# Moving the decay matrices of a Mamba-2 scan from ScalarE and per-head VectorE products to a chain of VectorE, ScalarE and GpSimd

**Trace summary.** One profiled execution on the slowest core, in us unless ns is written; L12 is line 12 of the kernel. 1 busy time (PEld: TensorE's weight loads), 2 busy tenths in 40 slices (PEclk: granted clock), 3 DMA queues, 4 the chain that ended last, 5 costly groups with the idle time before them and its releaser, 6 DMA issues.

```text
span 1428.1 us, 16575 instructions
## 1 busy us (share of the span) xinstructions
PE 1382.7 (97%) x6588; PEld 1150.2 (81%) x6588; DVE 604.5 (42%) x707; ACT 708.7 (50%) x912; POOL 585.3 (41%) x200
## 2 busy tenths in 40 slices
PE   7999999898999999999999999999999999999997
PEld 5888887787788887888888787788888888888885
DVE  3333445755433334333435747655334421433333
ACT  5444345524444435544436677557543654644442
POOL 3444342634233444444442244445443432434442
PEclk9999998999999999999999999999999999999998
DMA  8555553312455554555643544345664543555550
GB/s 326 201 176 177 177 180 115 118 60 89 157 187 196 180 177 177 196 187 177 214 168 126 216 165 177 118 150 175 234 217 168 169 158 116 188 188 197 178 177 30
DMA packets 37217, 242.16 MB, mean 170 GB/s; under 512 B 5632, under 2 KB 6176, under 8 KB 9120
## 3 DMA queue, kind: packets, MB, share of 16 engines
q1 hardware_dynamic: 35264, 234.18, 47.6%
q10 hardware_dynamic: 1888, 7.07, 1.3%
HBM read 240.16 MB, written 1.08 MB: 169 GB/s over the span
## 4 chain that ended last, share of the span: by engine, by line
PE 91%; DVE 5%; ACT 2%; issue 1%; DMA 0%; POOL 0%; POOLq 0%; SPq 0%; DVEq 0%; ACTq 0%
PE acc L310 27%; PE acc L312 27%; PE acc L311 27%; PE work L849 2%; PE work L786 1%; PE work L483 1%; DVE wlo L291 1%; PE work L1639 1%; DVE mix L2164 1%; PE work L332 1%; ACT whi L286 1%; ACT junk L344 1%; PE work L794 0%; PE work L2355 0%; PE work L2330 0%
## 5 line engine op out<-in xcount | busy, mean ns | idle before, releaser
L291 POOL TENSOR_TENSOR wlo<-raw,whi 128x2048 fp32r<-128x2048 f32 (+1 forms) x112 | 521.4, 4658 | 718.1 <-ACT whi L286 717.5
L310 PE MATMUL acc<-whi,xT_hi 128*128 128x512 f32 x1152 | 464.6, 403 | 8.6 <-DVE xT_lo L371 5.0
L286 ACT ACTIVATE whi<-raw 128x2048 fp32r<-128x2048 f32 (+1 forms) x223 | 417.5, 1885 | 91.2 <-PE acc L312 86.2
L312 PE MATMUL acc<-whi,xT_lo 128*128 128x512 f32 x1152 | 453.5, 394 | 0.0
L311 PE MATMUL acc<-wlo,xT_hi 128*128 128x512 f32 x1152 | 453.3, 393 | 0.0
L291 DVE TENSOR_TENSOR wlo<-raw,whi 128x2048 fp32r<-128x2048 f32 x111 | 291.2, 2624 | 252.0 <-ACT whi L286 247.9
L310 PEld LDWEIGHTS acc<-whi,xT_hi 128*128 128x128 f32 x1152 | 219.3, 190 | 54.7 <-issue 7.9
L312 PEld LDWEIGHTS acc<-whi,xT_lo 128*128 128x128 f32 x1152 | 218.9, 190 | 47.2
L311 PEld LDWEIGHTS acc<-wlo,xT_hi 128*128 128x128 f32 x1152 | 219.5, 191 | 42.4 <-issue 0.2
L310 PE MATMUL acc<-whi,hid_hi 128*128 128x512 f32 x352 | 137.6, 391 | 0.0
L312 PE MATMUL acc<-whi,hid_lo 128*128 128x512 f32 x352 | 137.1, 390 | 0.0
(11 more groups left out here) (357 smaller groups left out, 1333.4 us busy)
## 6 DMA issues: line engine op xcount, KB each, us to landing
raw<-in_t_ffn_up SPq DMA_DIRECT2D x87, 1024.0 KB, 4.9
raw<-in_t_m_in SPq DMA_DIRECT2D x52, 1024.0 KB, 4.9
raw<-in_t_ffn_down SPq DMA_DIRECT2D x40, 1024.0 KB, 5.0
raw<-in_t_m_os SPq DMA_DIRECT2D x8, 1024.0 KB, 4.8
raw<-in_t_xa_kv SPq DMA_DIRECT2D x8, 1024.0 KB, 5.0
raw<-in_t_ffn_down SPq DMA_DIRECT2D x8, 512.0 KB, 3.5
raw<-in_t_m_out SPq DMA_DIRECT2D x4, 1024.0 KB, 4.9
sum_rows<-row_scratch ACTq DMA_DIRECT2D x4, 1024.0 KB, 5.3
```

Of the source, the lines that this page charges most:

```text
L286: act.activation(granule(whi, u, i), granule(raw, u, i), ACT.Copy).then_inc(hi_ready, 1)
L291: eng.tensor_tensor(granule(wlo, u, i), granule(raw, u, i), granule(whi, u, i).bitcast(F32), ALU.subtract).then_inc(lo_odd if g % 2 else l ...
L310: pe.matmul(banks[t][:, 0:u.n], xhi[:, kt, tok], hi[:, j, :], start=first, stop=False)
L312: mm = pe.matmul(banks[t][:, 0:u.n], xlo[:, kt, tok], hi[:, j, :], start=False, stop=last)
```

**Timings so far.**

- time, median of 3 runs: 1432.79 us (1429.84 to 1434.25)
- the profiled execution: time, span: 1429.84 us, 1428.1 us
- busy: TensorE / ScalarE / VectorE / GpSimd: 97% / 50% / 42% / 41%
- chain that ended last: TensorE / VectorE / ScalarE: 91% / 5% / 2%
- stretch with the four groups: about 850 to 950 us of the span

**Reference program.**

```python
    la = (dt * a).reshape(b, c, l, g, k).transpose(0, 1, 3, 4, 2)
    acs = jnp.cumsum(la, axis=-1)
    seg = acs[..., :, None] - acs[..., None, :]
    causal = jnp.tril(jnp.ones((l, l), dtype=bool))
    decay = jnp.exp(jnp.where(causal, seg, -jnp.inf))
    cb = jnp.einsum('bclgn,bcsgn->bcgls', cc, bc)
    y_diag = jnp.einsum('bcgls,bcgkls,bcsgkp->bclgkp', cb, decay, x)   # x already times dt
```

**Change tried.** For each group and chunk the difference of the running sums, clipped at 0, is now made by VectorE (`differences`, one instruction for each head, with subtraction and minimum in one) in place of ScalarE's eight Relu instructions. ScalarE keeps one exponential over the 8 heads. GpSimd multiplies the whole tile by dt, and VectorE multiplies the whole tile by `cb` in one instruction, where it had eight instructions that did both. The differences of group g+1 stand in VectorE's list behind the outputs of group g. ScalarE does both chunks in one place. The product with `v` (`product_v` before) now stands behind the outputs and differences of its group. GpSimd's products stand in its list ahead of the group's weight splits. A row load now waits for the differences that read the buffer it fills.

```diff
@@ m2_scalar
         split("m2.b0", 0)
-        decays(act, 0, 0)
+        decays(act, 0)
+        row_loads(act, 2)
         split("m2.b0", 1)
-        decays(act, 0, 1)
-        row_loads(act, 2)
 
         group_state(act, 0)
         split("m2.c1", 0)
-        decays(act, 1, 0)
-        decays(act, 1, 1)
+        decays(act, 1)
         row_loads(act, 3)
...
         split("m2.v1", 1)
-        decays(act, 2, 0)
 
         evac("c1", proj[:, 0, :, :])
-        decays(act, 2, 1)
+        decays(act, 2)
         ya_round(act, 0)
...
         group_state(act, 2)
-        decays(act, 3, 0)
         split("m2.z0", 0)
-        decays(act, 3, 1)
+        decays(act, 3)
         split("m2.z0", 1)
...
-    def decays(act, g, t):
-
-        act.wait_ge(S[f"rows_loaded{g}"], 16)
-        if g:
-            act.wait_ge(S["y_diag"], 2 * (g - 1) + t + 1)
-        for h in range(HPG):
-            n = t * SSM_H + g * HPG + h
-            alink(act.activation(mix[t][:, h, :], sum_rows[g % 2][:, h, t * P:(t + 1) * P], ACT.Relu,
-                                 scale=-1.0, bias=csum[:, n:n + 1]))
-        await_own(act)
-        act.activation(flat(mix[t]), flat(mix[t]), ACT.Exp, scale=-1.0).then_inc(S["decay2"], 1)
+    def decays(act, g):
+
+        for t in range(NT):
+            act.wait_ge(S["diff2"], 2 * g + t + 1)
+            act.activation(flat(mix[t]), flat(mix[t]), ACT.Exp).then_inc(S["decay2"], 1)
@@ m2_vector
+        differences(dve, 0, 0)
+        differences(dve, 0, 1)
         split("m2.b0")
         mixes(dve, 0)
-        product_v(0)
-        outputs(dve, 0)
+
+        outputs_and_differences(dve, 0)
+        (the product with v0, as in product_v before)
         split("m2.c1")
         conv_a(dve, 0)
 
         mixes(dve, 1)
         split("m2.v1")
-        outputs(dve, 1)
+        outputs_and_differences(dve, 1)
 
         product_a(dve, 0)
         split("m2.b1")
         mixes(dve, 2)
-        product_v(1)
-        outputs(dve, 2)
+
+        outputs_and_differences(dve, 2)
+        (the product with v1)
         split("m2.z0")
         conv_a(dve, 1)
 
         mixes(dve, 3)
         split("m2.z1")
-        outputs(dve, 3)
+        outputs_and_differences(dve, 3)
...
+    def differences(dve, g, t):
+
+        dve.wait_ge(S[f"rows_loaded{g}"], 16)
+        if g:
+            dve.wait_ge(S["y_diag"], 2 * (g - 1) + t + 1)
+        for h in range(HPG):
+            n = t * SSM_H + g * HPG + h
+            df = dve.tensor_scalar(mix[t][:, h, :], sum_rows[g % 2][:, h, t * P:(t + 1) * P],
+                                   csum[:, n:n + 1], 0.0, ALU.subtract, ALU.min)
+        df.then_inc(S["diff2"], 1)
+
     def mixes(dve, g):
 
         dve.wait_ge(S["cb_ready"], NT)
         for t in range(NT):
-            dve.wait_ge(S["decay2"], 2 * g + t + 1)
-            for h in range(HPG):
-                n = t * SSM_H + g * HPG + h
-                st = dve.scalar_tensor_tensor(out=mix[t][:, h, :], in0=mix[t][:, h, :], scalar=dt_[:, n:n + 1],
-                                              in1=cb[:, SSM_G * t + g, :], op0=ALU.mult, op1=ALU.mult)
-            st.then_inc(S["mix_ready"], 1)
+            dve.wait_ge(S["decay_dt"], 2 * g + t + 1)
+            both = cb[:, SSM_G * t + g:SSM_G * t + g + 1, :].broadcast_to([P, HPG, P])
+            dve.tensor_tensor(mix[t][:, :, :], mix[t][:, :, :], both, ALU.mult).then_inc(S["mix_ready"], 1)
@@ outputs, now outputs_and_differences
         dve.tensor_tensor(x_tok[g][:, 0, :], bank(2), dx[:, 0, :], ALU.add).then_inc(S["y_ready"], 1)
+        if g < SSM_G - 1:
+            differences(dve, g + 1, 0)
         dve.wait_ge(S["y_off_done"], g + 1)
...
         dve.tensor_tensor(x_tok[g][:, 1, :], bank(2), y_off[:, :], ALU.add).then_inc(S["y_ready"], 1)
+        if g < SSM_G - 1:
+            differences(dve, g + 1, 1)
@@ m2_pool, group(g)
             pool.sem_inc(S["dx_ready"], 1)
+            for t in range(NT):
+                pool.wait_ge(S["decay2"], 2 * g + t + 1)
+                pool.tensor_tensor(mix[t][:, :, :], mix[t][:, :, :],
+                                   heads_over(dt_[:, t * SSM_H + n:t * SSM_H + n + HPG], HPG, P),
+                                   ALU.mult).then_inc(S["decay_dt"], 1)
@@ row_loads
+        act.wait_ge(S["diff2"], 2 * (g - 1))
```

More of the change, by code:

```diff
@@ L2078, in m2_vector @@
         ssm_conv(5, 12)
[L2080 to L2085, removed]
+        differences(dve, 0, 0)
+        differences(dve, 0, 1)
         split("m2.b0")
         mixes(dve, 0)
-        product_v(0)
-        outputs(dve, 0)
+        outputs_and_differences(dve, 0)
+        wait_unit_done(dve, units["m2.v0"])
+        await_read(dve, "c0")
+        for t in range(NT):
+            dve.scalar_tensor_tensor(out=proj[:, 0, t, :], in0=m2_banks("v0")[t], scalar=rstd[:, t:t + 1],
+                                     in1=proj[:, 0, t, :], op0=ALU.mult, op1=ALU.mult).then_inc(S["dve_read"], 1)
         split("m2.c1")
@@ L2100, in m2_vector @@
         mixes(dve, 2)
-        product_v(1)
-        outputs(dve, 2)
+        outputs_and_differences(dve, 2)
+        wait_unit_done(dve, units["m2.v1"])
+        await_read(dve, "c1")
+        for t in range(NT):
+            dve.scalar_tensor_tensor(out=proj[:, 0, t, :], in0=m2_banks("v1")[t], scalar=rstd[:, t:t + 1],
+                                     in1=proj[:, 0, t, :], op0=ALU.mult, op1=ALU.mult).then_inc(S["dve_read"], 1)
         split("m2.z0")
@@ L2160, in mixes, with outputs_and_differences @@
         for t in range(NT):
-            dve.wait_ge(S["decay2"], 2 * g + t + 1)
-            for h in range(HPG):
-                n = t * SSM_H + g * HPG + h
-                st = dve.scalar_tensor_tensor(out=mix[t][:, h, :], in0=mix[t][:, h, :], scalar=dt_[:, n:n + 1],
-                                              in1=cb[:, SSM_G * t + g, :], op0=ALU.mult, op1=ALU.mult)
-            st.then_inc(S["mix_ready"], 1)
-    def outputs(dve, g):
+            dve.wait_ge(S["decay_dt"], 2 * g + t + 1)
+            both = cb[:, SSM_G * t + g:SSM_G * t + g + 1, :].broadcast_to([P, HPG, P])
+            dve.tensor_tensor(mix[t][:, :, :], mix[t][:, :, :], both, ALU.mult).then_inc(S["mix_ready"], 1)
+    def outputs_and_differences(dve, g):
         per_head = "p (h c) -> p h c"
```

**Effect.** Change in run time: +0.72%.

| | before | changed |
|---|---|---|
| time, median | 1432.81 us (1429.84 to 1434.25) | 1441.88 us (1441.65 to 1442.0) |
| ratio | | 1.0072, 95% interval 1.0052 to 1.009 |
| the profiled execution: time, span | 1429.84, 1428.1 us | 1443.67, 1441.5 us |

The change makes the kernel slower by 0.7%: 9 us between the medians, 10 us by the ratio, which rests on more executions than the medians (nine of the changed kernel, 1439.62 to 1445.49 us). The two profiled executions lie further apart (13.8 us) than the medians, since the one of before is the fastest of its kernel and the one after lies above its median.

A forecast was written before the change was run, and what follows sets the result against it. TensorE was taken to bound the stretch, waiting for the decay matrices only twice, 5.2 us in all. The terms -2.5, -1.1, +0.6 and +0.5 us sum to -2.5 us, giving 1430.3 us, range 1425 to 1437.

The forecast's parts named there:

- the late product with v: Product with v, now behind the outputs and differences: TensorE's transposes may wait for it, +0.6 us.
- Group 0: Group 0: differences run ahead, the chain to the mix takes 4.4 us, TensorE's wait of about 2.5 us vanishes, -2.5 us.
- Group 2: Group 2: the same GpSimd split still stands in front of the mix; only the shorter products help, -1.1 us.
- GpSimd's splits in groups 1 and 3: Groups 1 and 3: splits come 4.2 us later, nearly reaching the place where TensorE needs them, +0.5 us.
- the strongest other way: Groups 1 and 3: delayed GpSimd hands over splits late, about 4 us each, ending near 1438 us; chance of slower 0.23.

**Why the prediction was wrong.**

The prediction was 1430.3 us in a range of 1425 to 1437 us; the kernel took 1441.88 us, a ratio of 1.0072 (1.0052 to 1.009).

**The main cause.** Two parts of the change cost about 0.35 and 0.4% each, and they add up. One is the product with `v` put behind sixteen differences in VectorE's list: with the product alone put ahead again, the ratio fell from 1.0072 to 1.0038. The other is GpSimd's eight products with dt, with VectorE's eight whole-tile products with cb that follow them: with VectorE making both products again, head by head, it fell to 1.0033. With both parts undone it was 0.9997. That GpSimd's products cost by keeping VectorE out is seen in single places of the traces (eight differences took 5.81 us beside `x_end`, `dx` and such a product, and 4.13 us beside `x_end` and `dx` alone); what the form of VectorE's products adds was not measured by itself. TensorE pays twice, in waits (11.9 us in the four groups, against 5.2 us before) and in matmuls after three of these waits, which run at 1.2 GHz (0.43 us each) before they return to 2.4 GHz (0.23 us).

**The step that failed: the late product with v, sized at +0.6 us.** The product with v is VectorE's, and TensorE transposes it; that it now stands behind the outputs and differences was named as a possible wait. But the two waits for it took 4.2 and 3.7 us. The differences in front of it were taken at no more than the old products' 0.5 us each, in time that VectorE had idle. Run freely, eight of them took 1.65 us, well inside that. Those of the second chunk took 5.81 us, since GpSimd began `x_end`, two `dx` products and the product with dt just after they did. The prediction said itself that the two engines exclude each other on tiles in SBUF, and counted the differences only as a delay of GpSimd, not GpSimd's work as a delay of the differences. With GpSimd held back until they were done, they took 1.65 us and TensorE had no wait for the product.

The place was not harmful by itself: the kernel before with only the product moved behind the outputs, and no differences there, took 0.999 of its time (0.998 to 1.0001).

**Group 0, sized at -2.5 us: came out in the trace, but its cause is not shown.** The differences ran ahead, and TensorE's wait of 2.5 us for the first mix is gone. But the kernel before with only the product with v moved, which changes nothing up to that point, had no such wait in its trace either. In the kernel before one of the first eight products took 4.63 us beside GpSimd's split, in the other none did. So the 2.5 us hung on a collision that need not happen, and the agreement of this term is in part luck.

**Group 2, sized at -1.1 us: wrong.** The wait for the mix was 2.68 us and is now 2.92 us. The shorter product did not help, since the first mix, 1.21 us when undisturbed, took 5.6 us beside a split of GpSimd of 4.86 us all the same.

**GpSimd's splits in groups 1 and 3, sized at +0.5 us, and as the strongest other way at 4 us each: did not happen.** TensorE waits for none of GpSimd's splits in the changed kernel. The other way that was feared had the right sign and the wrong place: the delay reached TensorE through VectorE's list. Only in the kernel with GpSimd held back did TensorE wait for GpSimd's splits, 3.0 us in sum, and that kernel's ratio was 1.0092. The terms as the two traces show them, -2.5 + 0.2 + 7.9 us and a new wait of 1.1 us for a split of VectorE, make 6.7 us where the forecast had -2.5 us.

**Left out of the sum: the clock.** In the stretch of the four groups the mean granted clock fell from 0.98 to 0.92. The same 483 matmuls took 113.75 us in place of 100.68 us in the two traces: 6.75 us more of waits and 6.3 us more of busy time, which the lower clock accounts for. In these two traces a sum of waits alone is too small by about half. The clock did not fall after every wait: behind the wait of 2.5 us in group 0 of the kernel before it stayed at 1.00, and with the product put ahead again the waits were 9.8 us and the clock 0.98 (860 to 960 us). What decides it these runs do not show.

**GpSimd's products cost without the differences too.** With the differences back on ScalarE and GpSimd's products and the whole-tile products with cb kept, the ratio was still 1.0037. My theory before that run, that the loss needs the differences on VectorE, fell with it. The differences moved to VectorE cost nothing measurable where the product stands ahead and GpSimd's products are absent (0.9997).

That VectorE and GpSimd exclude each other is also stated by the Trainium skill, SBUF — State Buffer, section "Who interferes with whom": one shared pair of ports is locked for a whole instruction, by GpSimd, or by a VectorE instruction that has two inputs in SBUF or that streams one input over both ports. The traces agree: the differences (one input in SBUF) went from 1.65 to 5.81 us for eight beside GpSimd's work, and the mixes (two inputs in SBUF) from 1.21 to as much as 5.59 us for one. The same section says that an instruction with at most one input in SBUF, outside the modes with two ports, does not contend; the sixteen instructions of the convolution, with one input from PSUM and one from SBUF, agree: beside GpSimd's splits they took 0.464 to 0.472 us each, not one of them longer.

**What to carry to other kernels.**

Work taken off an engine with slack (ScalarE, 66 of 100 us busy here) and put on VectorE and GpSimd is not priced by the instructions alone: VectorE instructions with all their operands in SBUF took turns with GpSimd here, so look up what the other one runs at that moment. In a list that runs in order, put what the bottleneck engine asks for first ahead of work that is needed later, the more so where that work can be stretched. A wait of the matmul engine can cost again behind itself, in matmuls at the lower clock: after waits of 4.23, 2.92 and 3.74 us here, though not after every wait. And a wait seen in one trace can be a collision that another execution does not have, so before it is counted as a gain it is worth a second trace.

**What the runs showed of the hardware that was not expected.**

VectorE and GpSimd take turns by whole instructions, so many short ones are hit once by each instruction of the other side. In the changed kernel the eight differences of group 1, chunk 1, ran beside four GpSimd instructions of 1.0 to 1.9 us, the longest difference took 1.95 us in place of 0.27, and together they took 4.2 us longer than alone. Beside one split of 4.6 us, a single difference took 4.57 us and the other seven ran freely. It works in the other direction too: with GpSimd held back, two of its splits took 11.00 us (9.4 us at the mean of the kernel before, 4.68 us each), and a VectorE split 6.63 us in place of 2.28 us.
